# Asking for the third head's U rows ahead of the first head's last V rows in a PEER layer

## The chip, the cores and the metric

One core of a Trainium2 chip runs the whole program. The metric is the device time of one execution in microseconds. The engines are TensorE (PE; its weight loads are listed apart as PEld), VectorE (DVE), ScalarE (ACT), GpSimd (POOL) and the DMA queue's SyncE (SP). Each runs its own list of instructions in order and waits on semaphores that the others raise. Sixteen DMA engines move the data.

## The reference, cut to what matters

One decoder layer over 256 tokens of 2048 channels: two token mixers, a gated sum, a norm, and then the part that matters here, a PEER channel mixer. Every token has 8 PEER heads. Each head picks 16 of 16384 experts for it, reads a row of `peer_u` and a row of `peer_v` for each, and adds up the V rows, weighted by what the U rows give:

```python
best_s, best_j = lax.top_k(cand_s.reshape(T, PEER_HEADS, PEER_TOPK * PEER_TOPK), PEER_TOPK)
idx = jnp.take_along_axis(cand_i.reshape(T, PEER_HEADS, PEER_TOPK * PEER_TOPK), best_j, axis=-1)
g = jax.nn.softmax(best_s, axis=-1).astype(u.dtype)
...
act = jax.nn.gelu(jnp.einsum('cd,chkd->chk', xc, jnp.take(expert_u, ic, axis=0))) * gc
return jnp.einsum('chk,chkd->cd', act, jnp.take(expert_v, ic, axis=0))
```

A row is 2048 floats. 256 tokens, 8 heads and 16 experts make 32768 rows from each table.

## The kernel before, in words

The tokens are two tiles of 128. A tile with a head is one round, which the text calls a head: rounds 0 to 7 are the first tile, 8 to 15 the second (in the code H, `PH` = 8, `last` = 15). A round has 16 experts e per token. For one e, one indirect DMA fetches 128 rows of 2048 floats (one per token, 1,048,576 bytes). Four e make a group (`GROUP` = 4). U(H,q) is group q of the U rows of head H, V(H,q) that of the V rows; q is 0 to 3. The "third head" is H = 2. There are 8 buffers for U rows (`uslot`) and 8 for V rows (`vslot`): group q uses buffers 0 to 3 if q is even, 4 to 7 if odd.

- **GpSimd** asks for all these rows, in an order written out by hand. `u_group(H, ahead, q)` asks for U(H+ahead,q). It waits until the dots of the group two before it in the same buffers are done (`dots_done`), and at q = 0 for the head's indices (`topk_ok`). `v_group(H, q)` asks for V(H,q) and waits until TensorE is through with the V group that had these buffers (`pv_done`). Each first copies its four indices (L484) and then issues four DMAs (L496 for U, L504 for V). The first eight V requests have functions of their own (`first_v`, L509). All requests go on one queue.
- **VectorE** computes the dot products of a U group (`dots`, L1955, four per group) and the polynomial of the gelu. In `dots(H, ...)`, behind group 0 and ahead of group 1, stands `topk(H+1)`, which chooses the next head's experts (L1859 to L1910). It waits for `stage_ok`, that is for ScalarE's copy of that head's scores (`stage_scores`, L1234).
- **ScalarE** turns the dots of a group into gates (`weigh`, L1256 and L1259) and makes a diagonal matrix of each expert's gates (`diagonals`, L1268). For the first head it does `diagonals(0,q)` for all q, then `modulation(3)` (L1181, a copy out of PSUM of 128x2048), and then enters its loop with `stage_scores` for head 3, `weigh` for U(2,0) and the diagonals of head 1.
- **TensorE** multiplies each diagonal with its V rows and adds up in PSUM (`products`, four matmuls per expert, all on L563; the trace lists eight instructions per expert). It waits for `in_v` (rows landed) and `diag_ok`. Behind the 16 products of head 0 it does its part of `modulation(3)`, and then head 1.

So the chain at the end of head 0 is written like this, on TensorE and on ScalarE:

```python
products(0, 0)
pe.wait_ge(sc_out, 12)
modulation(3)
...
for q in range(1, TOPK // GROUP):
    weigh(0, 1, q)
    diagonals(0, q)
modulation(3)
```

Of the kernel before, what the change touches and what calls it, by code (L numbers as in the profile page):

```python
# [26 lines left out]
PH, NK, TOPK = 8, 128, 16  # L27
# [20 lines left out]
GROUP = 4  # L48
# [53 lines left out]
def build(nc, t, out):  # L102
    with ExitStack() as ctx:
# [344 lines left out]
        def _(pool):  # L448

            me = Chain(pool, pool_s)  # L450
# [30 lines left out]
            def index_group(ix, H, e):  # L481

                pool.sem_inc(pool_gate, 1)
                me.do(pool.tensor_copy(ix[:, e % 8:e % 8 + GROUP], arena[:, bass.ds(H * TOPK + (o_idx + e), GROUP)].bitcast(U32)))  # L484
                me.wait()
                pool.sem_inc(pool_gate, 1)

            def u_group(H, ahead, q):

                e = ahead * TOPK + q * GROUP  # L490
                if q == 0:
                    pool.wait_ge(topk_ok, H + (ahead + 1))
                pool.wait_ge(dots_done, H * TOPK + (e + GROUP))
                index_group(idxu, H, e)
                for s in range(e % 8, e % 8 + GROUP):
                    pool.indirect_dma_start(uslot[s], None, t["peer_u"][0], bass.IndirectOffsetOnAxis(idxu[:, s:s + 1], 0)).then_inc(in_u[s], 16)  # L496

            def v_group(H, q):

                e = q * GROUP  # L500
                pool.wait_ge(pv_done, H * TOPK + (e + GROUP))
                index_group(idxv, H, e)
                for s in range(e % 8, e % 8 + GROUP):
                    pool.indirect_dma_start(vslot[s], None, t["peer_v"][0], bass.IndirectOffsetOnAxis(idxv[:, s:s + 1], 0)).then_inc(in_v[s], 16)  # L504

            def first_v(s):

                pool.wait_ge(unit_used, 4 * B_WQ + (10, 12, 13, 14, 15, 16, 16, 16)[s])
                pool.indirect_dma_start(vslot[s], None, t["peer_v"][0], bass.IndirectOffsetOnAxis(arena[:, o_idx + s:o_idx + s + 1].bitcast(U32), 0)  # L509
                                        ).then_inc(in_v[s], 16)  # L510
# [7 lines left out]
            u_group(0, 1, 3)  # L518
            for s in (4, 5, 6, 7):
                first_v(s)  # L520
            for q in (2, 3):
                v_group(0, q)
            last = NT * PH - 1
            with pool.Fori(1, last - 2) as H:
                me.enter(H, 1, 2 * TOPK // GROUP)
                for q in range(TOPK // GROUP):
                    u_group(H, 1, q)
                    v_group(H, q)
            me.leave(last - 3)
            u_group(last - 1, 0, 0)  # L530
            v_group(last - 2, 0)
            v_group(last - 2, 1)
# [1524 lines left out]
```

## Time and profile before

| | us |
|---|---|
| time, median of 3 runs | 2333.32 |
| lowest and highest of the three | 2332.66, 2334.06 |
| profiled execution, its own time | 2334.12 |
| its span in the trace | 2332.4 |
| TensorE busy | 2073.0 (89% of the span) |
| VectorE busy | 1483.1 (64%) |
| GpSimd busy | 765.9 (33%) |
| ScalarE busy | 578.9 (25%) |
| mean granted TensorE clock | 0.932 of full speed |
| bytes moved | 807.81 MB, mean 346 GB/s |

The first half of the span is dense matrix work with TensorE nearly always busy. The PEER rows are fetched from about 1004 us on. The profile has a page with the span in 40 slices, timelines per engine, and windows that sum up any stretch; all of them count microseconds from the start of the span. The "granted clock" is the share of TensorE's full 2.4 GHz; 0.50 is 1.2 GHz.

### The profile page before, as it was taken

What the parts mean: (1) busy time and instruction counts of PE and PEld (TensorE: products, weight loads), DVE (VectorE), ACT (ScalarE), POOL (GpSimd) and SP (SyncE); (2) the same over time, 40 slices, a digit from 0 to 9 for tenths busy, and PEclk for the clock granted to TensorE, in tenths of its full rate; (3) what the DMA queues carried; (4) which work ended last, traced back from release to release, by engine and by line L of the source; (5) the groups of instructions that cost most, each with busy time, mean ns of one, the idle gap of its engine ahead of it and who ended that gap; (6) DMA issues with size and microseconds to landing.
All of it is one profiled execution on the core that took longest, in us unless ns stands there. A gap on an engine that the chain in (4) does not pass through costs nothing.

```text
span 2332.4 us, 23238 instructions
## 1 busy us (share of the span) xinstructions
PE 2073.0 (89%) x7716; PEld 1346.1 (58%) x7716; DVE 1483.1 (64%) x2123; ACT 578.9 (25%) x1113; POOL 765.9 (33%) x764
## 2 busy tenths in 40 slices
PE   4899999999999999999987887788888899888987
PEld 3788999977888887788433333333333333333433
DVE  5746767868877556579366646665666667465444
ACT  1012553563343333221121111111111111112011
POOL 0000000011110000045465555554554554555562
PEclk7899999999999999999999889988899988989998
DMA  9976767766998675779999999999999999999996
GB/s 353 386 226 213 249 221 248 240 230 229 382 344 282 206 253 180 251 299 409 368 422 421 422 422 422 422 422 422 422 421 421 421 422 421 421 421 422 421 423 272
DMA packets 215881, 807.81 MB, mean 346 GB/s; under 512 B 24797, under 2 KB 45941, under 8 KB 149493
## 3 DMA queue, kind: packets, MB, share of 16 engines
q0 software_dynamic: 92160, 604.02, 63.5%
q1 hardware_dynamic: 122984, 202.05, 25.3%
q8 instruction: 52, 0.85, 0.2%
q10 hardware_dynamic: 656, 0.66, 0.1%
q14 instruction: 29, 0.23, 0.0%
HBM read 804.57 MB, written 2.10 MB: 346 GB/s over the span
## 4 chain that ended last, share of the span: by engine, by line
PE 54%; DMA 18%; DVE 11%; POOL 6%; issue 6%; ACT 4%; SPq 1%; POOLq 0%; DVEq 0%; ACTq 0%
PE ps L563 53%; DMA front<-in_peer_u,arena 15%; DVE front L1955 4%; DVE arena L1456 2%; POOL arena L504 2%; POOL front L496 1%; DMA front<-in_w_ada 1%; POOL arena L496 1%; DMA front<-in_peer_v,arena 1%; DMA arena<-in_peer_v,arena 1%; POOL arena L484 1%; POOL front L504 1%; SPq L339 1%; DMA arena<-in_w_in 1%; DVE arena L1862 0%
## 5 line engine op out<-in xcount | busy, mean ns | idle before, releaser
L563 PE MATMUL ps<-arena 128*128 128x512 f32 (+5 forms) x2798 | 967.0, 499 | 221.8 <-ACT arena L1268 182.5
L563 PEld LDWEIGHTS ps<-arena 128*128 128x128 f32 (+1 forms) x2798 | 515.5, 207 | 655.5 <-issue 467.5
L1955 DVE CUSTOM_DVE_ANT_0 front<-front,arena 128x2048 f32<-128x2048 f32 x180 | 409.3, 2292 | 199.6 <-DMA front<-in_peer_u,arena 195.5
L563 PE MATMUL ps<-front,arena 128*128 128x512 f32 (+1 forms) x832 | 355.9, 577 | 2.0 <-DMA front<-in_peer_v,arena 2.0
L1955 DVE CUSTOM_DVE_ANT_0 arena<-arena 128x2048 f32<-128x2048 f32 x60 | 137.5, 2294 | 266.2 <-DMA arena<-in_peer_u,arena 265.4
L496 POOL DMA_INDIRECT front<-in_peer_u,arena x176 | 248.5, 1412 | 68.3 <-issue 44.8
L563 PEld LDWEIGHTS ps<-front,arena 128*128 128x128 f32 x832 | 157.4, 190 | 191.1 <-issue 186.2
L1256 ACT ACTIVATE arena<-arena 128x4 f32<-128x4 f32 x64 | 13.2, 207 | 906.4 <-DVE arena L1935 906.2
L1609 DVE TENSOR_TENSOR split_ring<-front,split_pada 128x2048 fp32r<-128x2048 f32 x72 | 165.0, 2291 | 111.5 <-ACT split_pada L1147 111.1
L484 POOL COPY arena<-arena 128x4 uint32 (+1 forms) x120 | 78.2, 652 | 375.1 <-PE ps L563 350.9
L455 POOL DMA_DIRECT2D arena<-in_w_ada x64 | 34.2, 535 | 491.7 <-DVEq L1521 198.4
L1147 ACT ACTIVATE split_pada<-front 128x2048 fp32r<-128x2048 f32 x70 | 134.2, 1916 | 232.2 <-PE ps L563 232.2
L504 POOL DMA_INDIRECT arena<-in_peer_v,arena x153 | 164.6, 1076 | 77.8 <-POOL arena L484 48.6
L563 PE MATMUL ps<-arena,front 128*128 128x256 f32 (+2 forms) x864 | 174.8, 362 | 4.0 <-DVE arena L1469 3.5
L563 PEld LDWEIGHTS ps<-arena,front 128*128 128x128 f32 x864 | 153.6, 196 | 23.7 <-DVE arena L1469 3.6
L563 PE MATMUL ps<-split_pada,split_ht 128*128 128x512 f32 x320 | 125.7, 393 | 0.0
L563 PE MATMUL ps<-split_f,split_ring 128*128 128x256 f32 x384 | 109.4, 285 | 0.0
L563 PE MATMUL ps<-split_pada,split_w 128*128 128x512 f32 x256 | 101.2, 395 | 1.8 <-DVE split_ring L1609 1.8
L460 POOL DMA_DIRECT2D arena<-in_w_ada x64 | 33.9, 530 | 208.2 <-DVE front L1705 101.3
L563 PE MATMUL ps<-split_ring,split_f 128*128 128x512 f32 x256 | 101.0, 395 | 0.0
L563 PE MATMUL ps<-split_ring,split_w 128*128 128x512 f32 x256 | 100.4, 392 | 0.0
L504 POOL DMA_INDIRECT front<-in_peer_v,arena x91 | 91.1, 1001 | 27.8 <-issue 27.8
(273 smaller groups left out, 2580.8 us busy)
## 6 DMA issues: line engine op xcount, KB each, us to landing
front<-in_w_in SPq DMA_DIRECT2D x68, 1024.0 KB, 7.6
arena<-in_w_ada POOLq DMA_DIRECT2D x128, 512.0 KB, 6.2
front<-in_w_ada SPq DMA_DIRECT2D x64, 512.0 KB, 7.8
front<-in_w_rnn_out SPq DMA_DIRECT2D x16, 1024.0 KB, 6.7
front<-in_w_mla_out SPq DMA_DIRECT2D x16, 1024.0 KB, 5.2
front<-in_w_o SPq DMA_DIRECT2D x16, 1024.0 KB, 5.1
front<-in_peer_wq SPq DMA_DIRECT2D x11, 1024.0 KB, 9.8
arena<-in_w_ukv SPq DMA_DIRECT2D x16, 512.0 KB, 5.8
```

The source lines that it names most:

```text
L339: sp.dma_start(ring[s].rearrange("p (t h c) -> p t h c", t=2, h=2)[:, :, h, :], ada_g[:, bass.ds(i * 8 + 2 * s, 2), h, j, :]).then_inc(in_ ...
L455: pool.dma_start(ada_raw[i % 3], ada_v[:, i % KT:i % KT + 1, 2 * D + 1024 * (i // KT):2 * D + 1024 * (i // KT + 1)].rearrange("p t c -> p ...
L460: pool.dma_start(ada_raw2[kt % 4], ada_v[:, kt:kt + 1, bass.ds(n * 1024 + 4 * D, 1024)].rearrange("p t c -> p (t c)")).then_inc(in_ada2[kt ...
L484: me.do(pool.tensor_copy(ix[:, e % 8:e % 8 + GROUP], arena[:, bass.ds(H * TOPK + (o_idx + e), GROUP)].bitcast(U32)))
L496: pool.indirect_dma_start(uslot[s], None, t["peer_u"][0], bass.IndirectOffsetOnAxis(idxu[:, s:s + 1], 0)).then_inc(in_u[s], 16)
L504: pool.indirect_dma_start(vslot[s], None, t["peer_v"][0], bass.IndirectOffsetOnAxis(idxv[:, s:s + 1], 0)).then_inc(in_v[s], 16)
L563: return pe.matmul(o, l, r, start=start, stop=stop, skip_group_check=True, **k)
L1147: A(whi[s % 2], ring[s], ACT.Copy).then_inc(whi_ok, 1)
L1256: me.do(A(zs[:, c0:c1], zu[:, c0:c1], ACT.Sigmoid, scale=GELU_S))
L1456: STT(part, raw, cact[:, kt:kt + 1], part, ALU.mult, ALU.add).then_inc(ada_used, 1)
L1609: TT(wlo[s], ring[s], whi[s % 2].bitcast(F32), ALU.subtract).then_inc(wlo_ok, 1)
L1955: V.tensor_tensor_reduce(uslot[s], uslot[s], h2[T], 1.0, 0.0, ALU.mult, ALU.add, zraw[:, s:s + 1]).then_inc(dots_done, 1)
```

## The change

GpSimd's list is changed in one place, and only its order: the same requests are made, with the same waits. Before, V(0,2) and V(0,3) came directly behind the first V rows, and the loop from head 1 on asked for U(H+1,q) ahead of V(H,q). Now the four U groups of head 2 go each ahead of one of V(0,2), V(0,3), V(1,0), V(1,1), then come V(1,2) and V(1,3), and the loop starts at head 2.

```diff
-            for q in (2, 3):
-                v_group(0, q)
+            for q in range(TOPK // GROUP):
+                u_group(1, 1, q)
+                v_group(*((0, q + 2) if q < 2 else (1, q - 2)))
+            v_group(1, 2)
+            v_group(1, 3)
             last = NT * PH - 1
-            with pool.Fori(1, last - 2) as H:
-                me.enter(H, 1, 2 * TOPK // GROUP)
+            with pool.Fori(2, last - 2) as H:
+                me.enter(H, 2, 2 * TOPK // GROUP)
                 for q in range(TOPK // GROUP):
                     u_group(H, 1, q)
                     v_group(H, q)
-            me.leave(last - 3)
+            me.leave(last - 4)
```

Written as a list, GpSimd's order from the first V rows on is:

- before: V(0,2) V(0,3) U(2,0) V(1,0) U(2,1) V(1,1) U(2,2) V(1,2) U(2,3) V(1,3) U(3,0) V(2,0) ...
- now: U(2,0) V(0,2) U(2,1) V(0,3) U(2,2) V(1,0) U(2,3) V(1,1) V(1,2) V(1,3) U(3,0) V(2,0) ...

GpSimd, the first place: the last three of the first V rows (L509) and what follows them, before the change. L484 is the copy of four indices, L504 are V rows, L496 U rows.

```order
L509 DMA arena<-in_peer_v,arena 128x2048 x2
L484 COPY arena<-arena 128x4
L504 DMA arena<-in_peer_v,arena 128x2048
L504 DMA front<-in_peer_v,arena 128x2048 x2
L504 DMA arena<-in_peer_v,arena 128x2048
L484 COPY arena<-arena 128x4
L504 DMA arena<-in_peer_v,arena 128x2048
L504 DMA front<-in_peer_v,arena 128x2048
L504 DMA arena<-in_peer_v,arena 128x2048 x2
```

And now, from the same point:

```order
L509 DMA arena<-in_peer_v,arena 128x2048 x2
L484 COPY arena<-arena 128x4
L496 DMA arena<-in_peer_u,arena 128x2048 x2
L496 DMA front<-in_peer_u,arena 128x2048 x2
L484 COPY arena<-arena 128x4
L504 DMA arena<-in_peer_v,arena 128x2048
L504 DMA front<-in_peer_v,arena 128x2048 x2
L504 DMA arena<-in_peer_v,arena 128x2048
L484 COPY arena<-arena 128x4
L496 DMA front<-in_peer_u,arena 128x2048 x4
L484 COPY arena<-arena 128x4
```

U(2,0) has come between the first V rows and V(0,2), and U(2,1) follows V(0,2); V(0,3) comes only after both.

GpSimd, the second place: before the change, in the loop, V(H,1) and U(H+1,2) behind it (at H = 1 these are V(1,1) and U(2,2)).

```order
L484 COPY arena<-arena 128x4
L90 REGISTER_ALU
L504 DMA arena<-in_peer_v,arena 128x2048
L504 DMA front<-in_peer_v,arena 128x2048
L504 DMA arena<-in_peer_v,arena 128x2048 x2
L493 REGISTER_ALU
L484 ISA
L484 COPY arena<-arena 128x4
L90 REGISTER_ALU
L496 DMA arena<-in_peer_u,arena 128x2048 x2
L496 DMA front<-in_peer_u,arena 128x2048 x2
```

And now the end of the part ahead of the loop, from U(2,3) on:

```order
L484 COPY arena<-arena 128x4
L496 DMA front<-in_peer_u,arena 128x2048 x4
L484 COPY arena<-arena 128x4
L504 DMA arena<-in_peer_v,arena 128x2048
L504 DMA front<-in_peer_v,arena 128x2048
L504 DMA arena<-in_peer_v,arena 128x2048 x2
L484 COPY arena<-arena 128x4
L504 DMA arena<-in_peer_v,arena 128x2048
L504 DMA front<-in_peer_v,arena 128x2048 x2
L504 DMA arena<-in_peer_v,arena 128x2048
```

U(2,3) now stands ahead of V(1,1) and V(1,2); before, it stood behind both.

## Rows read from the trace of the kernel before

**Rows 1.** The page, part 2: GB/s in 40 equal slices.

```profile
GB/s 353 386 226 213 249 221 248 240 230 229 382 344 282 206 253 180 251 299 409 368 422 421 422 422 422 422 422 422 422 421 421 421 422 421 421 421 422 421 423 272
```

**Rows 2.** Busy time by engine in stretches; then granted clock, DMA share, GB/s.

```profile
core 0: us, PE busy (x) PEld busy (x) DVE busy (x) ACT busy (x) POOL busy (x), PEclk, DMA share, GB/s
1124.00:1126.00 2.00, 2.00 (x6) 0.95 (x5) 0.00 (x0) 0.83 (x4) 0.19 (x1) 1.00 0.73 307
1124.00:1134.00 10.00, 10.00 (x25) 4.42 (x24) 0.00 (x0) 2.15 (x8) 3.97 (x5) 1.00 0.72 262
1138.00:1140.00 2.00, 2.00 (x6) 0.81 (x5) 0.00 (x0) 0.40 (x1) 0.19 (x2) 1.00 0.63 266
1138.00:1146.00 8.00, 8.00 (x20) 3.46 (x19) 0.00 (x0) 0.40 (x1) 4.35 (x7) 1.00 0.68 255
1172.00:1176.00 4.00, 2.49 (x3) 1.17 (x4) 3.16 (x17) 3.49 (x11) 3.26 (x4) 0.67 1.01 420
1150.00:2300.00 1150.00, 959.00 (x1983) 407.22 (x1983) 682.70 (x1166) 178.39 (x582) 616.54 (x575) 0.89 1.01 422
```

**Rows 3.** Timeline of GpSimd around its first V groups: start, length, row, idle before.

```profile
1099.64 0.21 POOL L484 COPY arena<-arena 128x4 uint32<-128x4 uint32 x1 [6.00 <-DVE arena L1955]
1100.66 2.73 POOL L496 DMA_INDIRECT front<-in_peer_u,arena  x1 [0.81 <-POOL arena L484]
...
1114.04 1.89 POOL L509 DMA_INDIRECT arena<-in_peer_v,arena  x1 [0.30 <-issue]
1125.27 0.19 POOL L484 COPY arena<-arena 128x4 uint32<-128x4 uint32 x1 [9.34 <-PE ps L563]
1126.60 0.96 POOL L504 DMA_INDIRECT arena<-in_peer_v,arena  x1 [1.14 <-issue]
...
1139.00 0.19 POOL L484 COPY arena<-arena 128x4 uint32<-128x4 uint32 x1 [7.71 <-PE ps L563]
...
1152.83 0.19 POOL L484 COPY arena<-arena 128x4 uint32 x1 [1.57 <-PE ps L563]
...
1196.35 0.21 POOL L484 COPY arena<-arena 128x4 uint32 x1
```

**Rows 4.** Timeline of VectorE: dots of heads 1 and 2, and topk(3).

```profile
1090.53 2.29 DVE L1955 CUSTOM_DVE_ANT_0 front<-front,arena 128x2048 f32<-128x2048 f32 x1
...
1119.48 2.28 DVE L1955 CUSTOM_DVE_ANT_0 front<-front,arena 128x2048 f32<-128x2048 f32 x1
...
1156.56 2.29 DVE L1955 CUSTOM_DVE_ANT_0 arena<-arena 128x2048 f32<-128x2048 f32 x1 [34.06 <-DMA arena<-in_peer_u,arena]
...
1159.04 2.36 DVE L1955 CUSTOM_DVE_ANT_0 arena<-arena 128x2048 f32<-128x2048 f32 x1 [0.18 <-DMA arena<-in_peer_u,arena]
...
1172.24 0.49 DVE L1859 MAX8 arena<-arena 128x8 f32<-128x128 f32 x2 [4.95 <-ACT arena L1234]
...
1182.86 2.29 DVE L1955 CUSTOM_DVE_ANT_0 front<-front,arena 128x2048 f32<-128x2048 f32 x1
```

**Rows 5.** Timeline of ScalarE: a diagonal of head 0, modulation(3), stage copy.

```profile
1138.87 0.40 ACT L1268 ACTIVATE arena<-arena 128x128 f32<-128x128 f32 x1 [3.03 <-PE ps L563]
1169.90 1.88 ACT L1181 ACTIVATE front<-ps 128x2048 f32<-128x2048 f32 x1 [30.63 <-PE ps L563]
1171.68 0.41 ACT L1234 ACTIVATE arena<-arena 128x256 f32 x1
```

**Rows 6.** Timeline of TensorE: products of head 0; two that follow a stop.

```profile
1142.10 7.03 PE L563 MATMUL ps<-front,arena 128*128 128x512 f32 x16
...
1155.83 3.60 PE L563 MATMUL ps<-front,arena 128*128 128x512 f32 x8
1159.27 10.60 PE L563 MATMUL ps<-arena 128*128 128x512 f32 x48
1173.51 5.28 PE L563 MATMUL ps<-arena 128*128 128x512 f32 x8 [3.65 <-ACT arena L1268]
...
2085.49 6.67 PE L563 MATMUL ps<-arena 128*128 128x512 f32 x8 [2.99 <-ACT arena L1268]
```

## The prediction

> **What bounds the kernel now.** I read the page's 40 slices of 58.3 us first. From the 21st slice to the last but one, the DMA engines move 421 to 423 GB/s without a break [rows 1], and the window from 1150 to 2300 us says the same: 422 GB/s, while TensorE is busy for 959 of 1150 us [rows 2]. The PEER stage is bound by its transfers. Their bytes are fixed, so its end is its start, plus bytes over rate, plus every microsecond in which the queue is empty. Faster engines don't help there; gaps in the queue cost in full.
>
> So I looked for gaps. One request is 1,048,576 bytes, at 422 GB/s 2.485 us; a group of four is 9.94 us. The third head's first dots follow each other by 2.48 us (1156.56 and 1159.04) as their rows land [rows 4], which also shows that requests land in the order in which they were asked. There are two gaps near the change. From 1124 to 1134 us the core moves 262 GB/s, so 10 x (1 - 262/422) = 3.8 us are lost, and from 1138 to 1146 us, at 255 GB/s, 3.2 us [rows 2]. Both times GpSimd waits for TensorE: its copies for V(0,2) and V(0,3) start at 1125.27 and 1139.00, each after 9.34 and 7.71 us idle [rows 3]. Sum: **7.0 us** that the change can win.
>
> **The change part by part.** No instruction is added but one more written-out head in place of a loop pass; what moves is four copies and sixteen requests.
>
> *What is filled.* U(2,0) needs the dots of U(1,2) and the indices of topk(2). The copy for U(1,3), which waits for the dots of U(1,1), stands at 1099.64 [rows 3]; those of U(1,2) follow it and those of U(1,3) end at 1121.8, topk(2) at 1090.5 [rows 4]. GpSimd is free at 1115.9, behind the last of the first V requests [rows 3]. So U(2,0) is asked at about 1117, and U(2,1) right behind V(0,2), about 1132 to 1140. Both gaps are filled: -7.0 us.
>
> *Until when the queue then lasts.* In the window from 1124 to 1126 us 307 GB/s are 1.46 us at full rate: the first V rows are through at 1125.5 [rows 2]. Behind them now stand U(2,0), V(0,2), U(2,1), V(0,3), U(2,2), V(1,0): 24 requests, 59.6 us, to **1185.1**. U(2,2) needs only the dots of U(2,0), and V(1,0) the product of expert 11, which was through at 1152.83 before [rows 3]; both come long before 1175, when the queue would need them.
>
> *V rows that come later.* The queue also works against TensorE. How long from the end of a transfer to its use? The second gap begins at 1139.3 (266 GB/s from 1138 to 1140) and costs 3.2, so full rate is back at 1142.4 [rows 2]. The fifth request from there ends at 1154.8 and its dot starts at 1156.56 [rows 4]: 1.75 us. Now V(0,2) is behind U(2,0), its first rows usable at 1125.5 + 5 x 2.485 + 1.75 = 1139.6. TensorE needs them at 1138.7 (experts start 3.43 us apart: expert 9 at 1142.10, 13 at 1155.83 [rows 6]), nearly in time. V(0,3) is behind three groups: usable at 1125.5 + 13 x 2.485 + 1.75 = 1159.5, needed at 1152.4. TensorE stops for over 6 us. After stops of such a kind it ran at 1.2 GHz for a while: the first product of head 1, after 3.65 us idle, takes 5.28 us [rows 6], where the granted clock is 0.67 [rows 2], against 3.43 to 3.60: +1.8 (the worst such product, after 2.99 us idle, takes 6.67: +3.2 [rows 6]). So head 0's products end at 1159.5 + 4 x 3.43 + 1.8 = 1175.0 rather than 1166.1: **8.9 us late**.
>
> *Who waits for that.* This is the step that decides. U(2,3) needs the dots of U(2,1). These are behind topk(3) on VectorE, topk(3) waits for ScalarE's stage copy (1171.68), and that is behind modulation(3) (1169.90), which waits for TensorE to finish head 0 [rows 5, 6]. In the kernel before, topk(3) starts at 1172.24 with ScalarE as its releaser, and the dots of U(2,1) start at 1182.86 [rows 4]. Earlier rows for U(2,1) don't move this. With 8.9 us added they start at 1191.8. From the start of such dots to the next copy on GpSimd it is 1099.64 - 1090.53 = 9.1 us [rows 3, 4]. So U(2,3) is asked at **1200.9**, and GpSimd stands there from about 1160 on; V(1,1), V(1,2), V(1,3) and all of head 3 are queued behind. Before, V(1,1) came before U(2,3) and the queue never ran dry here.
>
> *The new gap.* From such a copy to full rate it took 1142.4 - 1139.0 = 3.4 us in the second old gap and 1125.5 + 3.8 - 1125.3 = 4.0 us in the first [rows 2, 3]; I take 3.7. VectorE will be in the dots of U(2,2) then. Beside dots the first request of a group took 2.73 us on GpSimd (1100.66), without them 0.96 (1126.60) [rows 3]: +1.8. Full rate at 1200.9 + 3.7 + 1.8 = 1206.4; gap 1206.4 - 1185.1 = **+21.3 us**. The Trainium skill, page "SBUF — State Buffer", section "SBUF: two separate sides", says that some VectorE operations lock GpSimd out of a shared port, so that it can't write the descriptors of its DMAs; the rows agree in kind. By that rule the penalty could be a whole dot, and the sum 0.5 us larger.
>
> *A second new gap.* V(1,3) waits for products 4 to 7 of head 1, hence for V(1,1). From the end of V(1,1)'s first transfer the queue has seven requests left (17.4 us). Until V(1,3) flows it takes 1.75, four products 13.7, the slow clock after the long stop 1.8 to 3.2, and 3.4 to 4.0 for the restart: 20.7 to 22.7. Taken: 21.2, **+3.8 us**. Behind it U(3,0), V(2,0), U(3,1) are each asked with 6 us or more in the queue, and the lead grows: no third gap.
>
> **Sum:** -7.0 + 21.3 + 3.8 = +18.1 us. On the profiled execution 2334.1 + 18.1 = 2352.2; on the median 2333.3 + 18.1 = **2351.4**. Its own bounds: with the short restarts and no port penalty -7.0 + 19.2 + 3.3 = +15.5, without the slow clock in head 0 +13.7; with the long ones and twice the +3.2 of the slow clock +21.3. So 2347 to 2354.6.
>
> The Trainium skill, page "DMA: Bandwidth & Descriptors", section "Specifications", gives some 358 GB/s as the HBM limit of a core. This trace has 422 [rows 2], and the measurement decides. By that figure, as an estimate, the 24 requests would last 70 us, V(0,3) would be 6 us later still, the new gaps would be some 16 and 1 us, and the sum about +10.
>
> **The rivals.**
>
> *The gaps are filled and nothing takes their place* (it ends on the other side): U(2,3) is asked before the queue is dry. Then -7.0 us, 2326.3. It decides at a copy by about 1185.1 - 3.4 = 1181.7. For it: 24 requests are a lead of 59.6 us. Against it: even in the old kernel the dots of U(2,1) start only at 1182.86, for a reason that has nothing to do with rows [rows 4, 5], and U(2,3)'s copy is at 1196.35 [rows 3].
>
> *V(0,3) is not late* (the engines serve V rows sooner than asked in order, or TensorE's stop is swallowed): modulation(3) stays at 1169.9, U(2,3) is asked at 1192.0, full rate at 1197.5, the gap is 12.4, the second stays: -7.0 + 12.4 + 3.8 = +9.2, 2342.5. Against it: landings in order, 2.48 us apart [rows 4].
>
> *The gaps cancel*: V(0,3) in time, no port penalty, and no second gap because TensorE stays fast: -7.0 + 10.6 = +3.6, 2336.9, within 0.2%.
>
> *TensorE stays slow for all four products* after its long stop, which it did not in head 1: another 5 to 10 us, 2356 to 2361.
>
> **How the numbers follow.** 0.2% (4.7 us) is about what a measurement of this kernel can tell from no change. Chances: the forecast 0.71, V(0,3) not late 0.10, gaps filled and nothing else 0.09, cancelled 0.05, slow TensorE 0.05. Only the gain is faster: 0.09; cancelled and a little around it is no change: 0.06; slower 0.85. The range takes in the forecast's bounds and the case above it on the low side: 2341 to 2356, with 0.81 in it.
>
> **What would show it.** In the changed trace: two gaps around 1125 and 1139 gone; TensorE stopped before expert 12 with a DMA as the releaser, until about 1159; topk(3) released by ScalarE at about 1181; GpSimd's copy for U(2,3) at about 1201 with VectorE as its releaser and tens of microseconds idle before it; the core near 0 GB/s from about 1185 to 1206 and again for 3 to 5 us near 1236; then 422 GB/s to the end, and the last transfer some 18 us later than before. I am wrong if U(2,3) is asked before 1182, if the gap is filled by something I don't see in GpSimd's list, or if the rate after it is not 422.

## The result, and the profile after

| | before | changed |
|---|---|---|
| median | 2333.69 us (4 runs, 2332.66 to 2338.18) | 2352.94 us (4 runs, 2351.90 to 2354.17) |
| profiled execution, its own time | 2334.12 us | 2353.59 us |
| span | 2332.4 us | 2351.9 us |

The ratio is 1.0077, with a 95% interval of 1.0062 to 1.0092: the changed kernel is slower by 19.3 us. 2351.4 was predicted. Within the pair of profiled executions the difference is 19.5 us.

The page's rates in 40 slices (58.8 us each) of the changed kernel:

```profile
GB/s 353 386 223 212 240 237 238 242 227 242 377 342 285 219 223 164 265 336 406 421 263 398 422 422 421 423 421 422 421 422 422 421 422 421 421 421 421 420 423 271
```

It answers to [rows 1]. The 20th slice, which holds the old gaps, is full (421 where 368 stood; the 19th, 406 against 409, ends before them), and right behind it stand 263 and 398 that were not there. Then 421 to 423 to the end, as before.

Windows of the changed kernel (busy time per engine, then granted clock, DMA share and GB/s):

```profile
1126.00:1134.00 8.00, 8.00 (x20) 3.55 (x19) 3.83 (x3) 1.65 (x6) 6.46 (x5) 1.00 1.01 421
1134.00:1140.00 6.00, 5.18 (x13) 1.96 (x11) 5.33 (x5) 0.80 (x2) 4.78 (x3) 1.00 1.02 421
1140.00:1146.00 6.00, 5.70 (x14) 2.59 (x15) 0.73 (x6) 0.00 (x0) 4.27 (x6) 1.00 1.01 422
1184.00:1186.00 2.00, 2.00 (x4) 0.96 (x3) 1.67 (x9) 1.15 (x1) 0.00 (x0) 0.50 0.75 311
1184.00:1210.00 26.00, 14.72 (x31) 6.08 (x29) 24.45 (x45) 5.17 (x13) 6.88 (x5) 0.76 0.23 84
1210.00:1230.00 20.00, 7.95 (x15) 3.54 (x16) 11.73 (x18) 3.69 (x15) 13.96 (x11) 0.63 0.99 391
1230.00:1244.00 14.00, 14.00 (x34) 6.27 (x33) 0.00 (x0) 1.62 (x4) 4.16 (x6) 1.00 0.80 322
1250.00:2320.00 1070.00, 896.41 (x1821) 377.86 (x1820) 635.44 (x1082) 164.49 (x541) 563.91 (x533) 0.89 1.01 422
```

The first three answer to the two gaps of [rows 2]: 421, 421 and 422 GB/s where 262 and 255 stood. The next five are the new loss. From 1184 to 1210 us the core moves 84 GB/s: 26 x (1 - 84/422) = 20.8 us lost. From 1210 to 1230 it is 391, 1.5 us. From 1230 to 1244 it is 322, 3.3 us. From there on 422 GB/s. The sum: -7.0 + 20.8 + 1.5 + 3.3 = +18.6 us of the 19.5.

GpSimd's timeline:

```profile
1125.62 0.18 POOL L484 COPY arena<-arena 128x4 uint32<-128x4 uint32 x1 [0.26 <-PE ps L566]
...
1133.10 1.77 POOL L484 COPY arena<-arena 128x4 uint32<-128x4 uint32 x1
...
1143.40 0.19 POOL L484 COPY arena<-arena 128x4 uint32<-128x4 uint32 x1
...
1159.54 0.94 POOL L504 DMA_INDIRECT arena<-in_peer_v,arena  x1 [0.31 <-issue]
1201.39 0.20 POOL L484 COPY arena<-arena 128x4 uint32<-128x4 uint32 x1 [40.91 <-DVE arena L1958]
1202.40 2.72 POOL L496 DMA_INDIRECT front<-in_peer_u,arena  x1 [0.81 <-POOL arena L484]
1205.43 1.89 POOL L496 DMA_INDIRECT front<-in_peer_u,arena  x1 [0.30 <-issue]
...
1212.76 2.35 POOL L504 DMA_INDIRECT arena<-in_peer_v,arena  x1 [0.81 <-POOL arena L484]
...
1237.64 0.18 POOL L484 COPY arena<-arena 128x4 uint32<-128x4 uint32 x1 [10.22 <-PE ps L566]
```

The copy at 1125.62 is V(0,2)'s; it now waits 0.26 us, not 9.34 [rows 3], since GpSimd is busy with U(2,0) until 1125.4. U(2,1) follows at 1133.10, V(0,3) at 1143.40. The last request of V(1,0) ends at 1160.5, and then GpSimd stands 40.91 us, with VectorE's dots as the releaser. That is U(2,3) at 1201.39. V(1,3) waits 10.22 us more for TensorE, at 1237.64.

VectorE, ScalarE and TensorE of the changed kernel:

```profile
1129.99 2.29 DVE L1958 CUSTOM_DVE_ANT_0 arena<-arena 128x2048 f32<-128x2048 f32 x1 [7.18 <-DMA arena<-in_peer_u,arena]
...
1181.76 0.49 DVE L1862 MAX8 arena<-arena 128x8 f32<-128x128 f32 x2 [40.92 <-ACT arena L1237]
...
1192.29 2.29 DVE L1958 CUSTOM_DVE_ANT_0 front<-front,arena 128x2048 f32<-128x2048 f32 x1
...
1202.01 2.29 DVE L1958 CUSTOM_DVE_ANT_0 arena<-arena 128x2048 f32<-128x2048 f32 x1
```

```profile
1139.22 0.40 ACT L1271 ACTIVATE arena<-arena 128x128 f32<-128x128 f32 x1 [3.03 <-PE ps L566]
1179.42 1.88 ACT L1184 ACTIVATE front<-ps 128x2048 f32<-128x2048 f32 x1 [39.80 <-PE ps L566]
1181.19 0.41 ACT L1237 ACTIVATE arena<-arena 128x256 f32 x1
```

```profile
1140.30 3.70 PE L566 MATMUL ps<-arena 128*128 128x512 f32 x8 [1.12 <-DMA arena<-in_peer_v,arena]
...
1160.18 5.33 PE L566 MATMUL ps<-arena 128*128 128x512 f32 x8 [5.88 <-DMA arena<-in_peer_v,arena]
...
1183.03 5.40 PE L566 MATMUL ps<-arena 128*128 128x512 f32 x8 [3.65 <-ACT arena L1271]
...
1222.05 5.11 PE L566 MATMUL ps<-arena 128*128 128x512 f32 x8 [23.33 <-DMA arena<-in_peer_v,arena]
1227.00 3.60 PE L566 MATMUL ps<-front,arena 128*128 128x512 f32 x8
```

VectorE has the third head's first rows 26.6 us earlier than before (1129.99 against 1156.56 [rows 4]), and then waits 40.92 us for ScalarE's copy (L1237, was L1234) to begin topk(3). ScalarE waits 39.80 us for TensorE. TensorE waits for V rows twice, 1.12 us before expert 8 and 5.88 us before expert 12 of head 0, and 23.33 us before product 4 of head 1.

### The profile page after: what moved, and what is told of

It reads as the page before. It is cut to its first block, busy times and chain, and to the rows that moved or that the text cites. A ratio compares the mean times of both kernels' runs of the same rounds, so it can differ in the third digit from the quotient of the medians.

```text
span 2351.9 us, 23212 instructions
## 1 busy us (share of the span) xinstructions
PE 2076.6 (88%) x7716; PEld 1347.4 (57%) x7716; DVE 1483.5 (63%) x2123; ACT 579.7 (25%) x1113; POOL 763.6 (32%) x764
## 4 chain that ended last, share of the span: by engine, by line
PE 53%; DMA 19%; DVE 10%; POOL 7%; issue 6%; ACT 4%; SPq 1%; POOLq 0%; DVEq 0%; ACTq 0%
PE ps L566 52%; DMA front<-in_peer_u,arena 15%; DVE front L1958 3%; POOL arena L504 2%; DMA arena<-in_peer_v,arena 2%; POOL front L496 2%; DMA front<-in_w_ada 1%; DVE arena L1459 1%; POOL arena L496 1%; POOL arena L484 1%; DMA front<-in_peer_v,arena 1%; SPq L339 1%; POOL front L504 1%; DMA arena<-in_w_in 1%; DVE arena L1865 0%
## 5 line engine op out<-in xcount | busy, mean ns | idle before, releaser
L496 POOL DMA_INDIRECT front<-in_peer_u,arena x176 | 241.3, 1371 | 68.5 <-issue 44.9
L484 POOL COPY arena<-arena 128x4 uint32 (+1 forms) x120 | 76.0, 634 | 395.2 <-PE ps L566 330.0
L504 POOL DMA_INDIRECT arena<-in_peer_v,arena x153 | 167.6, 1095 | 77.5 <-POOL arena L484 49.4
L504 POOL DMA_INDIRECT front<-in_peer_v,arena x91 | 94.1, 1034 | 29.3 <-issue 29.3
```

## The experiments

The runs were made in three sets, and each is compared with the kernel before of its own set. The median of the kernel before was 2334.42 us in the first set of four (21 runs), 2334.65 in the second (21), 2335.08 in the third (17). Orders of GpSimd are written as U and V with head and group, from behind the first V rows on.

**Only U(2,0) ahead.** The edit is to GpSimd's list in the changed kernel:

```diff
-U20 V02 U21 V03 U22 V10 U23 V11 V12 V13
+U20 V02 V03 U21 V10 V11 U22 V12 U23 V13
```

> Order U(2,0) V(0,2) V(0,3) U(2,1) V(1,0) V(1,1) U(2,2) V(1,2) U(2,3) V(1,3): only U(2,0) goes ahead of V rows of head 0; U(2,3) stays behind V(1,2), where it stood before the change. Theory (the loss is the stop of GpSimd at U(2,3), behind topk(3)): both old gaps of 7.0 us are filled by one group and half of the next, V(0,3) is usable at about 1149.5 and so not late, no new gap: 2333.7 - 7.0 = 2326.7 us, range 2325 to 2329. Rival (the loss comes from V rows that reach TensorE late): the same here, about 2327. Rival (the two old gaps were no loss, what bounds is elsewhere): 2333.7.

Measured: 2329.72 us, ratio 0.9979 (0.9970 to 0.9988), 4.7 us under the kernel before, 0.7 above my range. The large loss is gone, as both theories had it; 2.3 us of the 7.0 are missing. GpSimd's timeline shows where:

```profile
1196.11 0.19 POOL L484 COPY arena<-arena 128x4 uint32<-128x4 uint32 x1 [11.33 <-PE ps L571]
1197.11 2.16 POOL L504 DMA_INDIRECT arena<-in_peer_v,arena  x1 [0.81 <-POOL arena L484]
1199.57 2.77 POOL L504 DMA_INDIRECT front<-in_peer_v,arena  x1 [0.30 <-issue]
...
1217.22 1.29 POOL L484 COPY arena<-arena 128x4 uint32<-128x4 uint32 x1 [3.51 <-PE ps L571]
```

V(1,2) waits for TensorE with little left in the queue, its first requests are issued beside VectorE's dots (2.16 and 2.77 us each), and V(1,3) comes late for the same reason. In the stretches of 10 us from 1200 the rates are 388, 407, 372 and 391 GB/s. This profiled execution took 2335.7 us, the slowest of its eleven: it reached the stage 4.7 us later than the kernel before (TensorE's first row of products of 16 starts at 1119.33, against 1114.63), so its times are to be read 4.7 us earlier. My reading is that with 7 us less of gap ahead the queue ran earlier against TensorE, and a lead that had covered these waits was gone. Here that is argued from the timeline; the run with the same order and topk(3) freed, and the last version, both below, bear on it.

**ScalarE's copy for topk(3) early.** GpSimd's list as in the changed kernel:

```diff
             act.wait_ge(sc_out, 12)
+            act.wait_ge(topk_ok, 3)
+            stage_scores(1, 2)
             diagonals(0, 0)
```

Head 1 of ScalarE's loop is written out, without this copy.

> The changed kernel, GpSimd's list untouched; ScalarE copies the scores of head 3 (stage_scores) ahead of the diagonals of head 0 rather than behind modulation(3). V(0,3) still comes behind three groups and TensorE still stops before expert 12. Theory: topk(3) starts at about 1141 right behind the dots of U(2,0), U(2,3) is asked at about 1161 to 1166, the gap of 21 us is gone; a gap of about 2 us stays where V(1,3) waits for products 4 to 7: -7.0 + 2 = -5 against the kernel before, 2328.7, range 2327 to 2332. Rival (late V rows cost the time): V(0,3) is late by 9 us as in the changed kernel, so the time stays near 2345 to 2353.

Measured: 2350.44 us, ratio 1.0066 (1.0053 to 1.0080). My theory's number was missed by 22 us, and the rival's range was hit. The trace says why. VectorE, and GpSimd's copy for U(2,3):

```profile
1184.54 0.16 DVE L1918 RECIPROCAL arena<-arena 128x1 f32<-128x1 f32 x1 [33.97 <-ACT arena L1241]
```

```profile
1194.19 0.20 POOL L484 COPY arena<-arena 128x4 uint32<-128x4 uint32 x1 [34.46 <-DVE arena L1965]
```

L1918 is the reciprocal at the very end of topk(3), in `expert_gates`, and it waits 33.97 us for ScalarE's exponential (`gate_exp`, L1241). That stood behind modulation(3) too. topk(3) waits for ScalarE at two places (the text calls them its two doors); I had opened one. U(2,3) was still asked at 1194.19. So this run didn't tell the theories apart; the one with both doors open, below, does.

**V(0,3) ahead of U(2,1).**

```diff
-U20 V02 U21 V03 U22 V10 U23 V11 V12 V13
+U20 V02 V03 U21 U22 V10 U23 V11 V12 V13
```

> Order U(2,0) V(0,2) V(0,3) U(2,1) U(2,2) V(1,0) U(2,3) V(1,1) V(1,2) V(1,3): as in the changed kernel, but V(0,3) ahead of U(2,1), so that TensorE doesn't stop before expert 12. The same 24 requests stand ahead of U(2,3). Theory: modulation(3) starts 9 to 9.5 us earlier than in the changed kernel, U(2,3) is asked at about 1192, the first new gap shrinks from 20.8 to about 12, the second stays at 3 to 4: 2353 - 9.5 = 2343.5, range 2341 to 2346. Rival (late V rows cost the time, not the stop at U(2,3)): with V(0,3) in time about 2327 to 2334.

Measured: 2345.93 us, ratio 1.0050 (1.0036 to 1.0064); 11.5 us over the kernel before, and 7.8 to 9.1 us less over it than the changed kernel (19.3 and, in the second set, 20.6). ScalarE's modulation and GpSimd's copy for U(2,3):

```profile
1170.68 1.88 ACT L1189 ACTIVATE front<-ps 128x2048 f32<-128x2048 f32 x1 [32.75 <-PE ps L571]
```

```profile
1192.65 0.20 POOL L484 COPY arena<-arena 128x4 uint32<-128x4 uint32 x1 [30.07 <-DVE arena L1963]
```

With V(0,3) in time the modulation starts 8.7 us earlier than in the changed kernel, and U(2,3) is asked 8.7 us earlier. V(0,3) being late is worth about what it delays U(2,3). With it in time, most of the loss is still there, which the rival (2327 to 2334) doesn't allow. The run doesn't exclude every late V row, though: TensorE now stops for 8.54 us before the first product of head 1, released by a DMA, since V(1,0) stands behind U(2,1) and U(2,2). That question is left to the run with both doors open.

**U(2,3) behind V(1,2).**

```diff
-U20 V02 U21 V03 U22 V10 U23 V11 V12 V13
+U20 V02 U21 V03 U22 V10 V11 V12 U23 V13
```

> Order U(2,0) V(0,2) U(2,1) V(0,3) U(2,2) V(1,0) V(1,1) V(1,2) U(2,3) V(1,3): the changed kernel with U(2,3) alone put back behind V(1,2). V(0,3) stays late by 9 us. Theory: V(1,1) keeps the queue busy to about 1195; V(1,2) is asked when product 3 of head 1 is through, about 1199, full rate at about 1202.5: gap 7 to 8 us, no second gap: -7.0 + 7.5 = about 0 against the kernel before, 2334, range 2332 to 2337. Rival (late V rows cost the time): 2345 to 2353.

Measured: 2338.08 us, ratio 1.0019 (1.0010 to 1.0028), 3.7 us over the kernel before: outside my range by 1 us, far from the rival's. Moving one group of four requests back takes away 15.6 to 16.9 of the 19.3 to 20.6 us. What is left above my number is the same kind of tail as in the first run: 367, 393 and 383 GB/s in the three stretches of 10 us from 1210 on.

**The changed kernel again.** Unchanged, as a base for the three beside it.

> The changed kernel itself, as the base for the runs beside it. Both theories: 18 to 20 us over the kernel before, some 2353.

Measured: 2355.22 us, ratio 1.0078 (1.0064 to 1.0091), 20.6 us over the kernel before.

**Both doors of topk(3) opened.** GpSimd's list as in the changed kernel; on ScalarE, against the run with the early copy (head 1 is written out here too):

```diff
+            gate_exp(1, 2)
             modulation(3)
             for q in range(TOPK // GROUP):
-                if q == 1:
-                    gate_exp(1, 2)
                 weigh(1, 1, q)
                 diagonals(1, q)
```

> GpSimd's list of the changed kernel. ScalarE does both steps that topk(3) needs ahead of modulation(3): the copy of head 3's scores (stage_scores) ahead of the diagonals of head 0, and the exponential of head 3's gates (gate_exp) right ahead of modulation(3). With the copy alone moved, VectorE stood 34 us in the end of topk(3), waiting for that exponential. Theory (the loss is GpSimd's stop at U(2,3), behind topk(3)): topk(3) ends at about 1152, U(2,3) is asked at 1160 to 1166, V(1,1) at 1176, V(1,2) at 1199; the 21 us gap is gone, 1 to 3 us are lost ahead of V(1,3): the kernel before -7.0 + 2 = about -5, 2329, range 2327 to 2332. Rival (late V rows at TensorE cost the time): V(0,3) stays late by 9 us, so 2343 or more.

Measured: 2331.10 us, ratio 0.9982 (0.9973 to 0.9991), 3.6 us under the kernel before and 24.1 us under the changed kernel beside it. GpSimd's list is word for word that of the changed kernel. Its copies for U(2,3), V(1,1), V(1,2) and V(1,3):

```profile
1164.50 0.19 POOL L484 COPY arena<-arena 128x4 uint32<-128x4 uint32 x1
...
1175.56 0.19 POOL L484 COPY arena<-arena 128x4 uint32<-128x4 uint32 x1 [5.38 <-PE ps L566]
...
1199.47 0.44 POOL L484 COPY arena<-arena 128x4 uint32<-128x4 uint32 x1 [18.23 <-PE ps L566]
...
1214.00 0.19 POOL L484 COPY arena<-arena 128x4 uint32<-128x4 uint32 x1 [7.37 <-PE ps L566]
```

U(2,3) is asked at 1164.50 without a wait. The other three now wait for TensorE, which has its V rows as late as in the changed kernel; what is lost (351 and 390 GB/s in the stretches from 1210 and 1220, 2.4 us) is at V(1,3), as expected. V(0,3) is as late as in the changed kernel: TensorE stands 5.91 us before expert 12 and starts it at 1159.71, and modulation(3) starts at 1179.0 (1160.18 and 1179.42 there). Yet the gap of 21 us is gone. So the late rows at TensorE cost that time only by way of topk(3) and GpSimd's order; the 2.4 us at V(1,3) are what they cost without topk(3).

**Only U(2,0) ahead, both doors open.** The order of the first run, the two moves on ScalarE of the run before this:

```diff
-U20 V02 U21 V03 U22 V10 U23 V11 V12 V13
+U20 V02 V03 U21 V10 V11 U22 V12 U23 V13
+            stage_scores(1, 2)
             diagonals(0, 0)
...
+            gate_exp(1, 2)
             modulation(3)
```

> GpSimd's order U(2,0) V(0,2) V(0,3) U(2,1) V(1,0) V(1,1) U(2,2) V(1,2) U(2,3) V(1,3) and both steps of topk(3) on ScalarE ahead of modulation(3). With the order alone, the run was 4.7 us under the kernel before, and its trace had 3 us left in two small gaps ahead of and behind V(1,2) and V(1,3), which wait for products 4 to 7 and so for the weights of U(2,1) behind topk(3). Theory: these close too, -7 against the kernel before, 2326 to 2328. Rival (gaps come from the lead that was given away, not from topk(3)): 2329 to 2331 as with the order alone.

Measured: 2330.87 us, ratio 0.9982 (0.9973 to 0.9991), 3.8 us under: my number missed, the rival's hit. 363 and 386 GB/s stand in the two stretches of 10 us from 1190 on, 1.4 and 0.9 us. V(1,2) is asked at 1192.73, when product 3 of head 1 is through, and the 28 requests ahead of it end at about 1195.5; U(2,3), which could have been asked long before, stood behind it. So the small gap ahead of V(1,2) doesn't come from topk(3); it fits the lead that was given away. With this order the two moves on ScalarE together gain nothing (-3.8 us with them, -4.7 without): freeing topk(3) helps only with an order that uses it.

**U(3,0) ahead of V(1,3).** The changed kernel, the loop begun at head 3:

```diff
-... U23 V11 V12 V13 U30 V20 ...
+... U23 V11 V12 U30 V13 V20 ...
```

> The changed kernel with U(3,0) asked ahead of V(1,3) (and the loop begun a head later still, the same order from V(2,0) on). U(3,0) needs only the dots of U(2,2), done by 1211, so the queue has four requests more when V(1,3) waits for products 4 to 7 of head 1. Theory: the second new gap (3.3 us in the trace of the changed kernel) closes and the first stays: 2353 - 3.3 = 2349.5, range 2348 to 2351. Rival (late V rows cost the time): no change, 2353.

Measured: 2350.32 us, ratio 1.0062 (1.0049 to 1.0076), 4.9 us under the changed kernel beside it. The intervals of the two ratios overlap, so the size is uncertain; the trace shows what closed. GpSimd's copies for U(2,3), U(3,0) and V(1,3):

```profile
1203.11 0.20 POOL L484 COPY arena<-arena 128x4 uint32<-128x4 uint32 x1 [42.27 <-DVE arena L1971]
...
1229.14 0.19 POOL L484 COPY arena<-arena 128x4 uint32<-128x4 uint32 x1
...
1240.12 0.18 POOL L484 COPY arena<-arena 128x4 uint32<-128x4 uint32 x1 [5.29 <-PE ps L579]
```

V(1,3) still waits for TensorE at 1240.12, but over U(3,0) the queue no longer runs dry: 424 GB/s in the stretches of 10 us from 1230 and 1240. The first gap is as before.

**ScalarE's early copy in the kernel before.** GpSimd's list as it was:

```diff
             act.wait_ge(sc_out, 12)
+            act.wait_ge(topk_ok, 3)
+            stage_scores(1, 2)
             diagonals(0, 0)
```

Head 1 is written out on ScalarE, as in the earlier runs with this move.

> The kernel before, GpSimd's list untouched, with ScalarE's copy of head 3's scores ahead of the diagonals of head 0. Control for what ScalarE's move does alone. Theory: in the kernel before nothing on GpSimd waits for topk(3) with an empty queue, so topk(3) starts some 5 us earlier and the time stays the same: 2334.6, range 2333 to 2336. Rival (the move itself speeds the kernel, which would have made the gain of the runs with both steps moved): 2331 or less.

Measured: 2333.97 us, ratio 0.9996 (0.9987 to 1.0005): no change clear of the noise. The interval leaves room for a gain of 3 us from this move at the most. (Only the copy was moved here; the exponential as well was not tried in the kernel before. With U(2,0) only ahead, both moves together gave nothing.)

**A version that uses all of it.**

```diff
-V02 V03 U20 V10 U21 V11 U22 V12 U23 V13
+U20 V02 V03 U21 V10 U22 V11 U23 V12 V13
```

against the kernel before, with both doors open on ScalarE. And the same with the loop begun at head 3:

```diff
-... U23 V12 V13 U30 V20 ...
+... U23 V12 U30 V13 V20 ...
```

> Order U(2,0) V(0,2) V(0,3) U(2,1) V(1,0) U(2,2) V(1,1) U(2,3) V(1,2) V(1,3), with both steps of topk(3) on ScalarE ahead of modulation(3). Each U group goes one V group ahead of where it stood before the change, and none stands before a wait that VectorE can't yet meet. Theory: U(2,3) is asked at about 1176, ahead of V(1,2) (1192), so the queue lasts to 1205 and no gap is left: 7 us under the kernel before, 2327.6, range 2326 to 2329.5. Rival (some other loss of 3 to 4 us takes the place, as in the two runs at 2331): 2330 to 2331.

> The run beside it with U(3,0) also ahead of V(1,3). Theory: no gap is left there to fill, so no change against that run, 2327.6, range 2326 to 2329.5. Rival (a gap ahead of V(1,3) is left in that run): up to 3 us under it.

Measured: 2327.22 us, ratio 0.9968 (0.9956 to 0.9980), and with U(3,0) also ahead of V(1,3) 2327.12 us, ratio 0.9967 (0.9954 to 0.9979). They are 7.9 and 8.0 us under the kernel before; the second step adds nothing. GpSimd's copies for U(2,3), V(1,2) and V(1,3), and the page's rates:

```profile
1175.77 0.19 POOL L484 COPY arena<-arena 128x4 uint32<-128x4 uint32 x1
...
1192.04 0.19 POOL L484 COPY arena<-arena 128x4 uint32<-128x4 uint32 x1 [9.57 <-PE ps L571]
...
1205.78 0.78 POOL L484 COPY arena<-arena 128x4 uint32<-128x4 uint32 x1 [8.05 <-PE ps L571]
```

```profile
GB/s 354 385 225 214 253 216 251 240 225 228 382 350 283 199 261 177 245 299 414 418 421 421 422 422 422 422 422 422 422 422 422 422 421 422 421 421 420 420 423 269
```

GpSimd still waits 9.57 and 8.05 us for TensorE. The queue doesn't notice. This order without the two moves on ScalarE was not run. An estimate from rows: topk(3) would hold U(2,3) until about 1192 (1182.86 + 9.1 [rows 3, 4]), full rate would follow at 1192 + 3.7 + 1.8 = 1197.5, and the 28 requests ahead of it last to about 1195, so some 2 us would be lost.

**One row of each.** The stretch from 1120 to 1250 us holds everything that the order touches. In each trace, one window (last number GB/s); here of the kernel before, the changed kernel, and the runs with U(2,0) only, U(2,3) behind V(1,2), both doors open, and the last version:

```profile
1120.00:1250.00 130.00, 111.39 (x270) 50.62 (x269) 62.35 (x114) 20.39 (x64) 74.99 (x69) 0.95 0.97 400
```

```profile
1120.00:1250.00 130.00, 96.02 (x235) 43.56 (x234) 50.57 (x90) 18.26 (x54) 59.30 (x54) 0.87 0.83 338
```

```profile
1120.00:1250.00 130.00, 114.11 (x279) 51.40 (x277) 65.52 (x112) 19.31 (x61) 75.69 (x66) 0.96 1.00 412
```

```profile
1120.00:1250.00 130.00, 110.36 (x267) 49.66 (x265) 58.58 (x100) 17.71 (x54) 71.43 (x62) 0.93 0.95 386
```

```profile
1120.00:1250.00 130.00, 115.16 (x279) 51.81 (x278) 66.00 (x131) 21.57 (x64) 73.11 (x68) 0.95 1.00 414
```

```profile
1120.00:1250.00 130.00, 116.71 (x285) 52.70 (x284) 69.63 (x138) 22.60 (x66) 73.14 (x71) 0.96 1.01 421
```

Lost is 130 x (1 - rate/422); beside it, what the medians say, each against the kernel before of its own set:

| kernel | GB/s | lost, us | lost against before | time against before |
|---|---|---|---|---|
| before | 400 | 6.8 | | |
| changed | 338 | 25.9 | +19.1 | +19.3 |
| changed again | 331 | 28.0 | +21.2 | +20.6 |
| U(3,0) ahead of V(1,3) | 345 | 23.7 | +16.9 | +15.7 |
| copy early | 354 | 20.9 | +14.1 | +16.0 |
| V(0,3) ahead of U(2,1) | 363 | 18.2 | +11.4 | +11.5 |
| U(2,3) behind V(1,2) | 386 | 11.1 | +4.3 | +3.7 |
| before, copy early | 403 | 5.9 | -0.9 | -1.1 |
| U(2,0) only | 412 | 3.1 | -3.7 | -4.7 |
| both doors open | 414 | 2.5 | -4.3 | -3.6 |
| U(2,0) only, both doors | 415 | 2.2 | -4.6 | -3.8 |
| last version | 421 | 0.3 | -6.5 | -7.9 |
| last version, U(3,0) too | 422 | 0.0 | -6.8 | -8.0 |

Over a spread of 28 us the times follow the lost microseconds of this one window within 2 us. The rates come from one execution of each kernel, the times from medians. Against the profiled execution's own time the two agree within 1.4 us, but for "U(2,0) only", whose profiled execution is 1.6 us over that of the kernel before where the window says -3.7; 4.7 us of that were lost before the window began.

## Why the prediction was right

- **The bound.** "Gaps in the queue cost in full": the last table says it for thirteen traces. The Trainium skill, page "DMA: Bandwidth & Descriptors", section "Specifications", has some 358 GB/s for HBM per core, as half of a stack's 716. The traces here, of one core that runs the program alone, have 421 to 423 once the rows stream, and the forecast rightly went by the measured rate; by the page's figure it had estimated +10.
- **What is filled, -7.0 us.** 421 to 422 GB/s where the gaps were. Right.
- **Until when the queue lasts, 1185.1.** The window from 1184 to 1186 has 311 GB/s, 1.5 us at full rate: dry at 1185.5. Right.
- **V rows that come later.** Expert 12 expected at 1159.5, started at 1160.18; the first product after the stop took 5.33 us, as the row it was taken from (5.28). The modulation came 9.5 us later than before, 8.9 expected; 0.36 us of that is that this execution reached the stage later (TensorE's first row of products of 16 starts at 1114.99, against 1114.63 before).
- **Who waits.** topk(3) expected at 1181, started at 1181.76, released by ScalarE; U(2,3) expected at 1200.9, asked at 1201.39, released by VectorE. This was the step on which the sign hung, and the runs with both doors open and with U(2,3) put back show it: 24.1 us and 15 to 17 us come back. What the prediction did not say, nor the text ahead of it, is that topk(3) waits for ScalarE twice, for the copy and for the exponential. For the changed kernel it made no difference, since both stood behind the modulation; for the second experiment it was the whole result.
- **The new gap, +21.3.** 20.8 us. The first request beside dots took 2.72 us, 2.73 was taken. The Trainium skill, page "SBUF — State Buffer", section "SBUF: two separate sides", has some VectorE operations lock GpSimd out of a shared port. The rows beside dots (2.72, 1.89 and 1.90 us, against 0.94 without) agree in kind; no run here shows the port itself.
- **What was missed, +1.5.** The sum takes the full rate from 1206.4 on. From 1210 to 1230 it is 391; finer, 359 from 1210 to 1215, 364 from 1215 to 1220, and 420 from 1220 on. The eight requests of U(2,3) and V(1,1) are all issued beside dots in that time, 1202.4 to 1221.7. Why this costs rate stays open. The requests of a group start 2.2 us apart, faster than the 2.485 us that each takes to move, and added up from the rates 5.1 MB, not quite five of them, had been moved at 1220, when GpSimd had issued seven, so the queue was not empty. While requests were queued, issue beside dots cost nothing (421 GB/s from 1134 to 1140).
- **The second gap, +3.8.** 3.3 us. In the changed kernel's second execution it was larger (365 and 286 GB/s in the stretches from 1230 and 1240: 4.6 us), and U(3,0) put into it brought 4.9 us back in the medians beside that one. The bounds were 3.3 and 5.3. No third gap followed, as forecast: 422 GB/s from 1250 on.
- **Sum.** +18.1 expected, +18.6 in the windows, +19.3 in the medians. The mechanism was right term by term. That the sums agree within 0.5 us is in part luck: the two gaps were taken 0.5 us too large each, and 1.5 us were missed.
- **The rivals.** V(0,3) in time: made as an experiment, +11.5 us where +9.2 was worked out; most of the difference is the missed tail. TensorE slow for all four products after its long stop: no; after 23.33 us idle the first product took 5.11 us, the second 3.60. The gain without a new gap: -7.0 was worked out, and the last version has -7.9 (its window says -6.5; the interval goes from -10.3 to -4.7). It was reached with another order and two moves on ScalarE together.

## What to carry to other kernels

In a stage that its transfers bound, the one number to follow is how many microseconds of requests stand in the queue; a wait of the issuing engine is free as long as that is longer, and costs in full from then on. Before a request is moved ahead of others in an engine's list, follow its own wait all the way back: here U(2,3)'s wait led through VectorE, ScalarE and TensorE to V(0,3), which the same change had put behind U(2,0) and U(2,1), and a list that gains at its head lost more than three times that at its tail. Moving the U groups of head 2 up by two V groups each gave the loss. Moving U(2,0) up by two and the others by one, and freeing what they wait for, gave the gain; how much of it the order alone would give was not tried.

## What the runs showed of the hardware that was not expected

- Requests of 1 MB issued beside VectorE's dots take 1.9 to 2.7 us each on GpSimd and start 2.2 us apart behind the first (1205.43, 1207.63 and 1209.84 in the changed kernel), instead of 0.94 us and 1.25 us apart (1126.60 and 1127.86 before). With requests in the queue this is invisible. Behind the long stop of the changed kernel, where the queue was empty, the same stretch lost 1.5 us more than the stop itself, by a cause that stays open.
- The first product after a stop of 23.33 us took 5.11 us, no more than after one of 3.65 us (5.28 before, 5.40 in the changed kernel); the next took 3.60. Around the long stop the granted clock is 0.50, so 1.2 GHz, from 1202 to 1224 us of the changed kernel, with TensorE idle until 1222.05; it is 0.77 in the next 2 us and 1.00 from 1226 on. Around the stop of 3.65 us it is 0.99 from 1182 to 1184, 0.50 in the next 2 us, when TensorE is at work again, 0.66 in the 2 us after those, and 1.00 from 1188 to 1190.
